# Transformer layer on eight cores: nine weight tiles instead of eleven ahead of the expert gathers, nine instead of seven behind them

### What does this kernel compute?

```python
def layer(x):                                   # x: (1, 256, 2048) float32
    proj = rms_norm(x, norm_mix) @ w_in         # q, k, v of 16 heads, indexer
    h = x + concat(attention_a, attention_b) @ w_out
    # PEER: 8 heads x 16 experts for each token
    xt = rms_norm(h, norm_ffn)
    qv = xt @ w_query                           # (tokens, 8, 2, 128)
    s1, s2 = qv[..., 0, :] @ sub_keys[0].T, qv[..., 1, :] @ sub_keys[1].T
    expert, g = the 16 best sums s1[i] + s2[j], softmax over them
    act = gelu(xt . expert_u[expert])           # rows of 2048 float32
    h = h + sum over (head, k) of g * act * expert_v[expert]
    gate = sigmoid(rms_norm(h, norm_ple) @ ple_gate)      # 2048 x 2048
    return h + gate * (p @ ple_proj)                      # 256 x 2048
```

### What does the change do?

Gate tiles 9 and 10 move from the front group to the head of `LATE`, which now holds gate 9 to 15 and both proj tiles. Their areas stay the two halves of the yt buffer; the other seven late tiles keep their slots. SyncE waits for `v_used >= 30` before the first late tile.

```diff
-LATE_FROM = 29
+LATE_FROM = 30
...
-LATE = [("gate", k) for k in range(RING + 2, KC)] + [("proj", 0), ("proj", 1)]
-BESIDE = [("v", 9)] + [("v", t) for t in range(11, 16)] + [("out", 8), ("gate", RING), ("gate", RING + 1)] + LATE
+LATE = [("gate", k) for k in range(RING, KC)] + [("proj", 0), ("proj", 1)]
+BESIDE = [("v", 9)] + [("v", t) for t in range(11, 16)] + [("out", 8)] + LATE
...
-    areas += [PICKED[pick_slot(2 * PICKS - SLOTS + j)] for j in range(len(LATE))]
+    areas += [PICKED[pick_slot(2 * PICKS - SLOTS + j)] for j in range(len(LATE) - 2)]
```

### Where does the old version spend its time?

How to read it: one execution, slowest core, us unless ns; L and a number is a source line. 1 busy time by engine, 2 the same in 40 slices (tenths; PEclk the granted TensorE clock), 3 DMA queues, 4 the chain that set the end, 5 groups by cost and what they waited for, 6 DMA issues and landing times.

```text
span 570.5 us, 7176 instructions; the slowest of 8 cores (562.4 to 570.5 us)
## 1 busy us (share of the span) xinstructions
PE 343.3 (60%) x2644; PEld 199.8 (35%) x2644; DVE 172.8 (30%) x296; ACT 85.1 (15%) x182; POOL 200.0 (35%) x145
## 2 busy tenths in 40 slices
PE   1799998999999998856756000000000466666587
PEld 1767867566889875632112000000000000000022
DVE  0900611130322842101000774777777100000011
ACT  2623234223323312100010000000000100000001
POOL 0884656405224630000000063679766423230000
PEclk9899998999999999988665555555555655555569
DMA  8999999969979989996999999999999999999993
GB/s 221 345 342 342 338 340 325 326 212 314 342 265 324 342 324 334 334 349 214 331 342 348 343 346 330 326 337 348 342 339 341 327 341 339 346 331 346 330 336 119
DMA packets 27204, 182.85 MB, mean 321 GB/s; under 512 B 3297, under 2 KB 3713, under 8 KB 6177
## 3 DMA queue, kind: packets, MB, share of 16 engines
q1 hardware_dynamic: 17666, 114.97, 59.6%
q0 software_dynamic: 9216, 67.11, 34.8%
q10 hardware_dynamic: 288, 0.31, 0.2%
HBM read 182.12 MB, written 0.26 MB: 320 GB/s over the span
## 4 chain that ended last, share of the span: by engine, by line
DMA 51%; PE 32%; DVE 7%; issue 5%; POOL 2%; ACT 2%; SPq 1%; DVEq 0%; ACTq 0%; POOLq 0%
DMA later<-in_u,expert_index 15%; DMA later<-in_v,expert_index 15%; DMA ring<-in_w_k 13%; DMA ring<-in_w_query 7%; PE bank L866 5%; PE bank L976 5%; PE bank L919 3%; PE bank L900 3%; PE bank L915 3%; PE bank L916 3%; PE bank L998 3%; DVE later L828 2%; PE bank L896 2%; POOL w_lo L376 1%; PE bank L1141 1%
## 5 line engine op out<-in xcount | busy, mean ns | idle before, releaser
L1141 PE MATMUL bank<-later,work 128*32 128x512 f32 x160 | 37.2, 1029 | 156.3 <-DVE work L833 131.9
L376 POOL TENSOR_TENSOR w_lo<-ring,w_hi 128x512 fp32r<-128x512 f32 x64 | 86.1, 1367 | 84.1 <-ACT w_hi L410 82.9
L866 PE MATMUL bank<-ring,own_t 128*32 128x512 f32 x448 | 65.4, 710 | 15.7 <-DMA ring<-in_w_query 13.3
L1141 PEld LDWEIGHTS bank<-later,work 128*32 128x32 f32 x160 | 4.8, 139 | 188.0 <-issue 188.0
L915 PE MATMUL bank<-x_hi,w_hi 128*128 128x256 f32 x256 | 67.1, 294 | 4.7 <-ACT w_hi L410 4.7
L916 PE MATMUL bank<-x_lo,w_hi 128*128 128x256 f32 x256 | 65.3, 287 | 0.0
L354 POOL DMA_INDIRECT later<-in_u,expert_index x20 | 36.2, 1809 | 82.0 <-DVE expert_index L817 59.9
L915 PEld LDWEIGHTS bank<-x_hi,w_hi 128*128 128x128 f32 x256 | 50.2, 196 | 7.2 <-issue 7.1
L828 DVE SCALAR_TENSOR_TENSOR later<-later,work 128x2048 f32<-128x2048 f32 x20 | 45.9, 2297 | 19.6 <-DMA later<-in_u,expert_index 19.2
L916 PEld LDWEIGHTS bank<-x_lo,w_hi 128*128 128x128 f32 x256 | 50.2, 196 | 0.1
L359 POOL TENSOR_TENSOR small<-small,const 128x8 f32<-128x8 f32 (+3 forms) x9 | 9.9, 1105 | 113.0 <-DVE small L570 99.3
(11 more groups left out here) (203 smaller groups left out, 344.5 us busy)
## 6 DMA issues: line engine op xcount, KB each, us to landing
ring<-in_w_k SPq DMA_DIRECT2D x16, 1024.0 KB, 16.4
ring<-in_w_q SPq DMA_DIRECT2D x16, 1024.0 KB, 21.9
ring<-in_w_query SPq DMA_DIRECT2D x16, 1024.0 KB, 18.6
ring<-in_w_out SPq DMA_DIRECT2D x15, 1024.0 KB, 18.0
ring<-in_w_v SPq DMA_DIRECT2D x10, 1024.0 KB, 14.8
ring<-in_w_gate SPq DMA_DIRECT2D x9, 1024.0 KB, 25.5
ring<-in_w_idx SPq DMA_DIRECT2D x16, 552.0 KB, 9.8
later<-in_w_v SPq DMA_DIRECT2D x5, 1024.0 KB, 13.0
```

Of the source, the lines that this page charges most:

```text
L376: nc.gpsimd.tensor_tensor(WL[:, u, :], w, WH[:, u, :].bitcast(F32), ALU.subtract).then_inc(lo_ready, 1)
L866: ins = mm(blocks(bank, b), lhsT, w[:, BW * b:BW * (b + 1)], start=first, stop=last)
L1141: ins = mm(blocks(PEERBANK, b), DG[:, g, :], PICKED[pick_slot(n)][:, BW * b:BW * (b + 1)], start=g == 0, stop=g == PICKS - 1)
```

### How fast was the old version?

| | before |
|---|---|
| median of three runs | 574.6 us (572.15 to 596.77) |
| profiled execution, time | 572.14 us |
| its span, slowest core | 570.5 us |
| spans of the eight cores | 562.4 to 570.5 us |
| PE / DVE / ACT / POOL busy | 60% / 30% / 15% / 35% |
| DMA | 182.85 MB, mean 321 GB/s |
| chain that ended last | DMA 51%, PE 32%, DVE 7%, issue 5% |

### What was expected?

The prediction took TensorE's gate tiles to bound the tail before, and the DMA engines' end after. proj ending near 561.5 us instead of 566.3 us takes 4 to 5 us off a 570.5 us span: 569 us, range 565 to 573.5 us.

### Did it help?

Change in run time: -0.68%.

| | before | after |
|---|---|---|
| median of seven runs each | 574.47 us | 569.45 us |
| lowest to highest | 571.51 to 596.77 us | 567.29 to 570.05 us |
| ratio after / before, 95% interval | | 0.9932 (0.9912 to 0.9951) |
| profiled execution, time | 572.14 us | 570.05 us |
| its span, slowest core (mean of eight) | 570.5 (567.4) us | 568.4 (564.7) us |

The change makes the kernel 0.7% faster, 3.9 us, with an interval of 2.8 to 5.0 us. Two of the seven runs before, 595.17 and 596.77 us, are slow runs, in which cores of a die have a lower granted clock, and stay out of the ratio; the mean of the other five is 573.0 us, against 569.1 us after, which is why the medians above differ by more (5.0 us).

What follows compares the result with a forecast made beforehand.

Steps and rivals of the forecast that it cites:

- The rows come forward by the bytes of two tiles: Gathers: with 2 MB moved from ahead of them and DMA engines not running dry, every row lands about 6 us earlier.
- The late tiles start one row later: Last v rows: with one row fewer exposed to the competing late tiles, about 1 us comes back.
- The gate tiles start 6 to 7 us earlier: Tail on TensorE: gate tiles start 6 to 7 us earlier and end near 558 us.
- The end of the DMA becomes the limit: Tail: DMA engines still end at about 560 to 561 us, the two proj tiles last, and become the limit.
- proj ends 0.8 us after landing: Last product: proj ends about 0.8 us after its tile lands, near 561.5 us, before near 566.3 us.
- The sum: Whole kernel: 4 to 5 us off a span of 570.5 us, or 0.8%, with the 4.2 us behind proj unchanged.
- The other side: Gathers held by something else do not move forward: nine tiles last until about 567 us, time about 575.5 us.
- the cap that it put over both: Tail: the DMA engines' end at about 560 to 561 us, with the two proj tiles last, limits the gain.

### Why was the prediction right?

The prediction was 569 us, in 565 to 573.5 us, and the change measured 569.45 us, 0.9932 of the time before (0.9912 to 0.9951). Its path was right: the gathers come forward, and the landing of the last tile takes over as the limit. Two of its terms were mis-sized, and that it came within 0.5 us is partly luck. The main cause: before, TensorE was the limit of the tail. It reached the last weight tile 3.8 us after that tile had landed (562.17 against 558.40 us, means of the eight cores' traces, as are the times below where no core is named). The change brings the gather rows forward, so TensorE gets there earlier, but the last tile lands no earlier (558.65 us), and that caps the gain at the slack that there was.

- **The rows come forward by the bytes of two tiles.** Said: about 6 us, since the DMA engines are full from the query stage on. Measured: `v` row 29 is taken 5.9 us earlier (521.9 for 527.8 us). It was said of every row, but the first `u` row is taken when VectorE is done with the routing, at 337.4 before and 337.2 us after; the third row has the lead (341.6 for 347.9 us). With seven late tiles begun at 30 used rows, so with the two tiles left in front, it does not (347.3 us). The tiles in front were said to be in by 341 us; on the slowest core the last two landed at about 346 us, as the gathers, issued from 327.8 us, shared the engines with them.
- **The late tiles start one row later.** Said: the last row gets back about 1 us of what it lost to the late tiles. This is the term that was mis-sized. Row 32 is taken 2.9 us behind row 31, where it was 6.2 us before, so 3.4 us came back, all of it. With nine late tiles begun at 29 rows the gap was 6.1 us again; with seven begun at 30 rows it was 3.3 us. The prediction let the late tiles compete from their issue on. Their packets flowed only 3 to 4 us behind it, and so fell on the last row alone, of which on the slowest core nearly all (0.85 of 1 MB) was still to come. Begun one row later, in the changed kernel, they met at most 0.2 MB of it. That the start was worth more than said did not move the end, as the last tile's landing set it.
- **The gate tiles start 6 to 7 us earlier.** It was 9.6 us (535.7 for 545.4 us). They were said to end near 558 us and did on the slowest core (558.5 us), but by two errors that cancel: the stage began earlier than said, and its gate tiles took 19.0 us instead of 16.1 us, as TensorE waited for those still on their way.
- **The end of the DMA becomes the limit.** Said: the last tile still lands at 560 to 561 us and sets the end. This is the step that carries the sum, and the limit was right; the landing was 558.7 us on the mean, 0.25 us later than before, and 562.2 us on the slowest core. In the changed kernel the last product begins 0.1 us after its tile's landing. With gate tiles 9 and 10 never loaded, the tile landed 5.2 us earlier and the kernel took 563.37 us, 0.9841 (0.9810 to 0.9872) of the time before.
- **proj ends 0.8 us after landing.** It was 2.0 us (558.65 to 560.63 us), the other mis-sized term. TensorE waits 4.4 us for tiles, its granted clock falls from 1.00 to 0.51 behind the first long wait, and the last tile takes 1.86 us instead of 1.05. With products into an unused bank filling the waits, the clock stayed at 1.00 and the tile took 1.06 us.
- **The sum.** Said: 4 to 5 us, with the last proj product ending near 561.5 us for 566.3 us. On the slowest cores it ended at 564.3 us, 2.0 us earlier. On the mean, by the traces: 3.8 us of slack, less 0.25 us by which the last tile lands later and 0.1 us between landing and product, less 0.8 us for the slower product: 2.6 us, as the mean of the cores' last products shows (563.2 to 560.6 us). The timed runs give 3.9 us (2.8 to 5.0) for the slowest core. The rest, about 1 us, is not assigned; it is no more than one execution differs from the next, since the mean span of the eight cores scatters by 0.8 us (standard deviation over the seven runs after). The 569 us does not come out of the sum either: 4 to 5 us off the profiled 572.14 us is 567 to 568 us, off the median of three runs, 574.6 us, it is 570 to 571 us.
- **The other side**, rows that don't move forward (575.5 us), did not happen.

Either half of the change gives much the same gain by itself: with nine late tiles begun at 29 rows 567.96 us, 0.9921 (0.9893 to 0.9948), and with seven begun at 30 rows 570.04 us, 0.9956 (0.9940 to 0.9973). The two do not add at the end. The first half moves the last row 6.4 us and the second 3.2 us forward, but the end can only follow as far as the last landing. The prediction treated them as terms of one sum and was saved by the cap that it put over both.

### What carries over to other kernels?

When a tail has two chains, here TensorE's products behind the last gather and the landing of the last weight tile, read the slack between them first: while the DMA engines are full up to the last landing, it bounds what a reordering of the same bytes can bring. Here it was 3.8 us, and two measures worth 6.4 and 3.2 us on one chain brought 2.6 us at the end in the traces. What moved the end beyond that was fewer bytes (5.6 us for 2 MB less) and, in the traces only, TensorE kept busy through its waits (1.0 us).

### What did the runs show of the hardware?

- A tile issued on SyncE's queue behind queued gathers did not slow the rows at once. Begun at 29 used rows, rows 30 and 31 kept their pace of 3.1 to 3.2 us each and only row 32 was late, by 3.1 to 3.4 us; begun at 30, row 32 was late by 0.3 us at most. A row taken 4.4 us behind the first issue was untouched, one due 7.4 us behind it was late. The packets of the two queues show why: in the kernel before, the tiles' packets began to flow 3 to 4 us behind the issue, and from 536 to 540 us on core 3 the gathers moved 0.66 MB and the tiles 0.62 MB. The Trainium skill (DMA: Bandwidth & Descriptors, Queues, rings and completion order) says that each DMA engine goes round the queues it has work for, a packet at a time. The even split on core 3 agrees; on other cores the end of the last row came in more slowly than that (core 2 moved some 0.02 MB of it in each us from 536 to 539 us, beside 0.3 MB of tiles); what the single DMA engines did there stays open.
- The last landing followed the bytes: 558.3 to 558.7 us in five kernels of the same bytes, though the first late tile was issued anywhere between 523.4 and 532.7 us, and 553.4 us with 2 MB less.
- TensorE's clock rose and fell within the tail. On core 7 after the change, the granted clock was 0.50 through the last `v` rows (busy for 24.59 of 39.00 us), 0.53 in the first 6.40 us of the gate tiles though busy for 6.36 of them, then 1.00 while it was busy for 9.46 of 9.50 us, and 0.51 after a stretch with 1.05 us of work in 3.40 us. The fall took the last tile from 1.05 to 1.86 us on the mean, and that tile is on the path to the end. The slow first microseconds are there before the change too (0.53 from 548.0 to 553.6 us on core 3), where the gate tiles themselves are the path.
